# Value projection of groups 1 to 7 as seven block products, with sums formed by GpSimd

**Trace summary.** One profiled execution on the slowest core, in us unless ns is written; L12 is line 12 of the kernel. 1 busy time (PEld: TensorE's weight loads), 2 busy tenths in 40 slices (PEclk: granted clock), 3 DMA queues, 4 the chain that ended last, 5 costly groups with the idle time before them and its releaser, 6 DMA issues.

```text
span 1635.2 us, 27105 instructions
## 1 busy us (share of the span) xinstructions
PE 1610.2 (98%) x9276; PEld 1219.3 (75%) x9276; DVE 748.3 (46%) x1962; ACT 459.2 (28%) x957; POOL 605.0 (37%) x1001
## 2 busy tenths in 40 slices
PE   9999999999999999999999999999999999999996
PEld 6767676766767676766678878787887877888885
DVE  4557566666657575767422323232332333323333
ACT  2515151423325151514111212121212222222222
POOL 1101111111101111011243555555657566667766
PEclk9999999999999999999999999999999999999998
DMA  9631705133241607064598687878797898889981
GB/s 281 214 139 68 254 3 195 62 130 127 87 170 36 220 0 244 1 200 143 182 380 302 220 329 274 325 272 323 289 344 291 307 335 309 323 324 342 341 310 58
DMA packets 165672, 357.84 MB, mean 219 GB/s; under 512 B 37719, under 2 KB 40696, under 8 KB 162681
## 3 DMA queue, kind: packets, MB, share of 16 engines
q1 hardware_dynamic: 131737, 303.11, 52.2%
q0 software_dynamic: 33888, 54.10, 9.2%
HBM read 329.43 MB, written 68.89 MB: 244 GB/s over the span
## 4 chain that ended last, share of the span: by engine, by line
PE 97%; DVE 1%; issue 1%; ACT 0%; POOL 0%; DVEq 0%; ACTq 0%; POOLq 0%
PE ps L1134 31%; PE ps L900 21%; PE ps L1213 13%; PE ps L994 10%; PE ps L928 7%; PE ps L1146 3%; PE ps L981 3%; PE ps L1115 2%; PE ps L958 1%; PE ps L941 1%; PE ps L1039 1%; PE ps L1030 1%; PE ps L885 1%; PE ps L1184 0%; PE ps L1166 0%
## 5 line engine op out<-in xcount | busy, mean ns | idle before, releaser
L387 POOL TENSOR_TENSOR pad<-mhalf 128x1 f32<-128x1 f32 x292 | 107.6, 368 | 882.9 <-DVE vmv L1526 252.2
L1134 PE MATMUL ps<-w_out_sb,w_in_sb 128*128 128x128 f32 (+4 forms) x3072 | 391.6, 287 | 3.3 <-issue 3.3
L1134 PEld LDWEIGHTS ps<-w_out_sb,w_in_sb 128*128 128x128 f32 x3072 | 381.1, 191 | 14.5 <-issue 14.1
L900 PE MATMUL ps<-cols_sb,w_in_sb 128*128 128x256 f32 (+1 forms) x1728 | 359.6, 368 | 0.0
L900 PEld LDWEIGHTS ps<-cols_sb,w_in_sb 128*128 128x128 f32 x1728 | 311.8, 190 | 44.7 <-issue 6.5
L1776 DVE TENSOR_TENSOR w_out_sb<-ps,w_out_sb 128x128 f32<-128x128 f32 (+4 forms) x128 | 39.2, 307 | 349.1 <-ACT w_out_sb L1389 349.0
L1389 ACT ACTIVATE w_out_sb<-ps 128x156 f32<-128x156 f32 (+4 forms) x124 | 35.9, 290 | 442.5 <-PE ps L1134 442.5
L1134 PE MATMUL ps<-w_out_sb,rows_sb 128*128 128x156 f32 (+4 forms) x1024 | 137.3, 287 | 0.0
L1134 PEld LDWEIGHTS ps<-w_out_sb,rows_sb 128*128 128x128 f32 x1024 | 131.2, 191 | 0.0
L994 PE MATMUL ps<-w_out_sb,cols_sb 128*128 128x512 f32 x280 | 122.5, 592 | 0.0
L928 PE MATMUL ps<-w_in_sb,cols_sb 128*128 128x512 f32 x272 | 122.3, 600 | 0.0
(11 more groups left out here) (283 smaller groups left out, 1965.8 us busy)
## 6 DMA issues: line engine op xcount, KB each, us to landing
w_in_sb<-in_w_gate SPq DMA_DIRECT2D x32, 2048.0 KB
w_in_sb<-in_w_up SPq DMA_DIRECT2D x16, 2048.0 KB
w_in_sb<-in_w_down SPq DMA_DIRECT2D x16, 2048.0 KB, 13.1
rows_sb<-in_w_up SPq DMA_DIRECT2D x16, 2048.0 KB
cols_sb<-in_w_down SPq DMA_DIRECT2D x16, 2048.0 KB, 13.2
w_out_sb<-in_w_out SPq DMA_DIRECT2D x28, 1024.0 KB, 6.6
w_out_sb<-w_mixed SPq DMA_DIRECT2D x20, 1024.0 KB, 5.8
rows_sb<-in_x SPq DMA_DIRECT2D x34, 512.0 KB, 4.2
```

What stands on the lines that cost most here:

```text
L387: return eng.tensor_tensor(pad[:, n:n + 1], mhalf[:, 0:1], mhalf[:, 0:1], ALU.mult)
L900: mm = pe.matmul(bank[:, cc * n:(cc + 1) * n], w_in_v[:, k, col:col + P], hT[:, k, 0:n], start=(k == 0), stop=(k == KD - 1))
L1134: mm = pe.matmul(bank[:, m * CH:m * CH + size], w[:, k, f * P:(f + 1) * P], xTm[:, k, 0:size], start=(k == 0), stop=(k == KD - 1))
```

**Timings so far.**

- median of 3 runs: 1637.7 us (1635.54 to 1639.51)
- profiled execution: time / span: 1636.82 us / 1635.2 us
- groups 1 to 7, from the timeline: about 89.6 us each
- busy: TensorE matmul / VectorE / ScalarE / GpSimd: 1610.2 / 748.3 / 459.2 / 605.0 us
- busy in the 89 us from 208 us: TensorE / VectorE / ScalarE / GpSimd: 89.00 / 56.57 / 30.02 / 11.97 us
- DMA share in that stretch / rate: 0.35 / 118 GB/s
- mean granted TensorE clock: 0.994 of full speed

**Reference program.**

```python
h = rms_norm(x, norm1_g)
z = h @ w_in                                   # [tokens, 1024] @ [1024, 2048]
u_a, v_a, x_b, g_b = split(z, 512 columns each)
vn = group_layer_norm(v_a)                     # 4 groups of 128 channels
out_a = u_a * (W_s @ vn + b_s)                 # W_s lower-triangular, inside chunks of 128 frames
xc = causal_conv4(x_b)
a, b = RG-LRU gates from xc;  hseq = scan(a, b)
out_b = hseq * gelu(g_b)
x = x + concat(out_a, out_b) @ w_out
x = x + hier_moe(rms_norm(x, norm2_g))         # 4 groups of 8 experts, top-1 group, top-2 inside
y = rms_norm(x, final_norm_g)
```

**Modification.** In groups 1 to 7 the value projection, a product of 256 x 1024 by 1024 x 512, is cut into 2 x 2 blocks and computed as seven products of 128 x 512 by 512 x 256, four matmuls of 256 columns each, in place of sixteen matmuls of 512 columns. Three of the weight blocks' sums are computed once by GpSimd in group 0 (one more replaces its block in place), stored to DRAM, and loaded again at the end of every group but the last. The sums of the turned inputs are computed by GpSimd at the end of each group. ScalarE copies the first product out of PSUM; VectorE combines the products into the value rows in SBUF, and takes the statistics of both tiles from there, before the second routing choice. After the last of these groups the replaced weight block is loaded again. The semaphores' declarations, and the unchanged branch for the other groups, which is only indented, are cut.

```diff
--- before.py
+++ after.py
@@ -86,6 +86,7 @@
         jobs += [f"h2T{t}a", f"h2T{t}b"] if t < prev else []
     jobs += (["lg0"] if prev else []) + ["v0"] + (["lp1"] if prev > 1 else [])
     jobs += [f"v{t}" for t in range(1, tiles)] + (["lg1"] if prev > 1 else [])
+    jobs += [] if plain else ["v2", "v3"]
     jobs += [f"ga{c}" for c in range(NC)] + ["gg0", "gg1"] + (["pf"] if prev else [])
     jobs += [f"s{t}" for t in range(tiles)] + ["u0", "u1"]
     jobs += [f"xT{j}" for j in range(4)] if ahead else []
@@ -135,6 +136,7 @@
         acc = nc.dram_tensor("acc_rows", [NTOK, DW], F32).ap()
         mixed = nc.dram_tensor("w_mixed", [3, P, 4 * BANK], F32).ap()
         h2_rows = nc.dram_tensor("h2_rows", [NTOK, D], F32).ap()
+        v_sums = nc.dram_tensor("v_weight_sums", [3, P, 4 * G], F32).ap()
         table = nc.dram_tensor("slot_table", [NE * SLOTS + CH, 2], U32).ap()
 
 
@@ -156,8 +158,11 @@
         gate_m = sb("gate_sb", [P, 4, NC, G])
         aT, qT, gt = (gate_m[:, i] for i in range(3))
         sS = xcT
+        v_w = [w_in_v[:, 4 * i:4 * i + 4, DA + G * j:DA + G * j + G] for j in range(2) for i in range(2)]
+        h_k = [hT[:, 4 * i:4 * i + 4, P * j:P * j + P] for i in range(2) for j in range(2)]
         sums = gate_m[:, 3].rearrange("p a b -> p (a b)").rearrange("p (s k n) -> p s k n", s=2, k=4)
         gS = sb("gS", [P, NC, G])
+        h_sum = ri[:].rearrange("p a b c -> p (a b c)").rearrange("p (s k n) -> p s k n", s=4, k=4)
         vn = sb("vn", [P, GT, DA])
         g1b = sb("g1b", [P, D])
         g2b = sb("g2b", [P, D])
@@ -501,6 +514,14 @@
                     if t == 0:
                         wait_full(sp, seg, it, "xT3")
                     load_x(g + 2, t, xa, xa_loaded)
+                if seg == "first":
+                    for i, n in enumerate((1, 2, 4)):
+                        sp.wait_ge(vw_ready, n)
+                        sp.dma_start(v_sums[i], gate_f[:, 4 * G * i:4 * G * i + 4 * G]).then_inc(vw_loaded, 16)
+                if seg == "final":
+                    wait_full(sp, seg, it, "v3")
+                    sp.dma_start(v_w[2], win[:, 0:4, DA + G:2 * DA]).then_inc(v_back, 16)
+
                 def store_x1(t, job):
                     wait_out(sp, seg, it, job)
                     sp.dma_start(rows(acc, g, t)[:, 0:D], xr[:, t]).then_inc(acc_stored[t], 16)
@@ -524,6 +545,9 @@
                     wait_full(sp, seg, it, "p7")
                     load_q(2, quarter(0, 0))
                     store_x1(1, "p7")
+                    if seg == "loop":
+                        for i in range(3):
+                            sp.dma_start(gate_f[:, 4 * G * i:4 * G * i + 4 * G], v_sums[i]).then_inc(vw_loaded, 16)
                 else:
                     for t in range(tiles):
                         store_x1(t, f"o{t}1")
@@ -707,6 +731,29 @@
                 pool.wait_ge(ix_loaded, 16)
                 gather(0, SEQ - G)
 
+            def value_weights():
+
+                pool.wait_ge(cat_ready, 1)
+                pool.wait_ge(h_ready, 1)
+                wait_full(pool, "first", 0, "v1")
+                nc.gpsimd.tensor_tensor(aT, v_w[2], v_w[3], ALU.add).then_inc(vw_ready, 1)
+                pool.wait_ge(vw_ready, 1)
+                nc.gpsimd.tensor_tensor(qT, aT, v_w[0], ALU.subtract).then_inc(vw_ready, 1)
+                nc.gpsimd.tensor_tensor(v_w[2], v_w[0], v_w[2], ALU.subtract).then_inc(vw_ready, 1)
+                pool.wait_ge(vw_ready, 2)
+                nc.gpsimd.tensor_tensor(gt, v_w[1], qT, ALU.subtract).then_inc(vw_ready, 1)
+
+            def input_sums(seg, it, n):
+
+                wait_out(pool, seg, it, "xT3")
+                pool.wait_ge(cat_ready, n)
+                nc.gpsimd.tensor_tensor(h_sum[:, 0], h_k[1], h_k[0], ALU.subtract).then_inc(h_sum_ready, 1)
+                nc.gpsimd.tensor_tensor(h_sum[:, 2], h_k[3], h_k[1], ALU.subtract).then_inc(h_sum_ready, 1)
+                pool.wait_ge(h_sum_ready, 4 * n - 3)
+                nc.gpsimd.tensor_tensor(h_sum[:, 1], h_k[3], h_sum[:, 0], ALU.subtract).then_inc(h_sum_ready, 1)
+                pool.wait_ge(h_sum_ready, 4 * n - 1)
+                nc.gpsimd.tensor_tensor(h_sum[:, 3], h_k[2], h_sum[:, 1], ALU.subtract).then_inc(h_sum_ready, 1)
+
             def group(g, tiles, prev, ahead):
                 if ahead == 0:
                     early_index()
@@ -726,6 +773,11 @@
                     early_rows()
                 for t in range(prev):
                     scatter((g - 1) * GT + t, t)
+                if isinstance(g, int) and g == 0:
+                    value_weights()
+                    input_sums("first", 0, 1)
+                elif ahead == GT:
+                    input_sums("loop", g - 1, g + 1)
                 for t in range(tiles):
                     root(GT + t, squares(g, "x1", t))
                 if prev:
@@ -918,7 +970,11 @@
                 if prev > 0:
                     fold_halves(seg, it, 0)
                 first_use(w1_loaded[1], 16)
-                for t in range(tiles):
+                if seg == "last":
+                    pe.wait_ge(v_back, 16)
+                if seg in ("loop", "final"):
+                    values(seg, it, g)
+                for t in range(0 if seg in ("loop", "final") else tiles):
                     bank = wait_free(pe, seg, it, f"v{t}")
                     for k in range(KD):
                         if t == 1 and prev > 1 and k == 0:
@@ -986,6 +1042,27 @@
                 if ahead:
                     wait_out(pe, seg, it, "xT3")
 
+            def values(seg, it, g):
+
+                def product(bank, lo, lhs, w):
+                    for k in range(4):
+                        mm = pe.matmul(bank[:, lo:lo + G], lhs[:, k, :], w[:, k, :], start=(k == 0), stop=(k == 3))
+                    return mm
+
+                bank = [wait_free(pe, seg, it, f"v{i}") for i in range(2)]
+                product(bank[0], 0, h_k[0], v_w[0]).then_inc(v_one, 1)
+                halves(seg, it, 1)
+                product(bank[1], 0, h_k[2], v_w[1])
+                pe.wait_ge(h_sum_ready, 4 * g)
+                pe.wait_ge(vw_loaded, 48 * g)
+                product(bank[1], G, h_sum[:, 1], qT).then_inc(full(seg, "v1"), 1)
+                fold_halves(seg, it, 1)
+                product(bank[0], G, h_sum[:, 2], v_w[2]).then_inc(full(seg, "v0"), 1)
+                bank = [wait_free(pe, seg, it, f"v{i}") for i in (2, 3)]
+                product(bank[0], 0, h_sum[:, 0], aT).then_inc(full(seg, "v2"), 1)
+                product(bank[1], 0, h_sum[:, 3], v_w[3])
+                product(bank[1], G, h_k[3], gt).then_inc(full(seg, "v3"), 1)
+
             def products(seg, it, g):
 
                 def product(job, lhs, s):
@@ -1280,8 +1357,16 @@
                     ins.then_inc(read(seg, f"xb{p}"), 1)
                 if prev > 0:
                     halves(seg, it, 0)
+                def keep():
+
+                    act.wait_ge(v_one, g)
+                    nc.scalar.copy(gS[:, 0], ps[JOBS.bank(seg, "v0")][:, 0:G]).then_inc(v_kept, 1)
+
+                strassen = seg in ("loop", "final")
                 if prev > 1:
                     h2_columns(seg, it, 1, g - 1, squares(g - 1, "x1", prev - 1) + 1)
+                    if strassen:
+                        keep()
                     halves(seg, it, 1)
 
                 def next_squares():
@@ -1318,6 +1403,8 @@
                     if p:
                         act.wait_ge(q_ready, g + 1)
                         nc.scalar.activation(qT[:, :, 0:n], qT[:, :, 0:n], ACT.Sqrt, scale=-1.0).then_inc(gain_ready, 1)
+                    if strassen and p == 0:
+                        wait_out(act, seg, it, "v3")
                     bank = wait_full(act, seg, it, f"gg{p}")
                     v = bank[:, 0:2 * n].rearrange("p (c n) -> p c n", c=2)
                     nc.scalar.copy(gS[:, 2 * p:2 * p + 2, 0:n], v)
@@ -1516,25 +1603,47 @@
                 if seg == "first":
                     dve.wait_ge(const_dma, 16 * N_CONST)
 
-                for t in range(tiles):
-                    bank = wait_full(dve, seg, it, f"v{t}")
-                    for c in range(NC):
-                        ins = V.bn_stats(vst[:, t, c, :], bank[:, c * P:(c + 1) * P])
-                    link(ins)
-                    carry(dve)
-                    for c in range(NC):
-                        ins = V.bn_aggr(vmv[:, t, c, :], vst[:, t, c, :])
-                    ins.then_inc(var_ready, 1)
-                    dve.wait_ge(vrs_ready, g * GT + t + 1)
-                    for c in range(NC):
-                        ins = V.tensor_scalar(vn[:, t, c * P:(c + 1) * P], bank[:, c * P:(c + 1) * P],
-                                              vmv[:, t, c, 0:1], vrs[:, t, c:c + 1], ALU.subtract, ALU.mult)
-                    ins.then_inc(read(seg, f"v{t}"), 1)
-                    if t == 0 and prev > 1:
-                        choose(seg, it, 1, g - 1)
```

(78 more changed lines are left out.)

**Estimate beforehand.** The prediction took TensorE to bound the kernel in these groups. Its terms were 1637.7 - 12.8 + about 1.5 = 1626.5 us, range 1623 to 1634 us.

**After the run.** New time over old: 0.9943, so faster.

| | before | changed |
|---|---|---|
| median | 1636.32 us (5 runs) | 1626.87 us (5 runs, 1625.48 to 1629.93) |
| ratio, 95% interval | | 0.9943 (0.9932 to 0.9955) |
| profiled execution: time / span | 1636.82 / 1635.2 us | 1627.18 / 1625.6 us |
| one group (first product of the value projection to the next) | 89.60 us | 87.95 us |

What follows compares the result with a forecast made beforehand.

Steps and rivals of the forecast that it cites:

- TensorE bounds these groups: Groups 1 to 7: TensorE never stands idle in a whole group's chain of waits, each row starting where the last ends.
- 1.83 us less a group, 12.8 us in all: Value projection on TensorE: 14.09 us a group falls to 12.26 us, over seven groups.
- 56 records of 0.219 us, 12.26 us: New value projection: seven products of four float32 matmuls, two records each, at the rate of 256-column matmuls.
- VectorE's chain leaves 0.8 us of slack, with 0.2 us of stall a group: Next rows' scaling: 1.93 us slack, TensorE 1.83 us sooner, VectorE 0.7 us sooner; 0.8 us left, 0.2 us stall allowed.
- GpSimd's sums fall where it is idle, so they cost nothing: Input sums fall behind the scatters in GpSimd's idle time; weight sums have over 14 us to land.
- the way to a slower kernel: VectorE's added work 3 us over estimate, or GpSimd's sums slowing VectorE: scaled rows over 2 us late, about 1642 us; slower 0.05.
- The allowance of 1.5 us: Added to the forecast sum as about 1.5 us, with 0.2 us of stall allowed a group.

**Why the prediction held, and which of its terms did not.**

The prediction was 1626.5 us (1623 to 1634); 1626.87 us was measured. Main cause of the outcome: in groups 1 to 7 TensorE works without a gap, and the change gives it fewer columns (seven eighths of them in the value projection). The value projection of a group went from 14.09 to 12.45 us and the group from 89.60 to 87.95 us. With one of the seven products computed twice, a group took 89.69 us and the whole kernel 1637.72 us, as slow as before the change (1636.95 us beside it). The group is the firmer of the two figures, for that kernel also had the slow scalings of group 0 described below, and 2.74 us less behind the groups than the first profile of the kernel before.

**TensorE bounds these groups: right.** The chain of waits stays on TensorE throughout groups 1 to 7, before and after.

**1.83 us less a group, 12.8 us in all: right in kind, 0.19 us a group too large.** It is 1.64 us, 11.5 us in all. The term that was mis-sized is the new projection, forecast as 56 records of 0.219 us, 12.26 us; it measured 12.45 us. The forecast took the rate from an uninterrupted stretch and compared it with the old sum, which holds the breaks. In the new one the last 32 records run at 6.99 / 32 = 0.218 us, but the first 8 at 1.81 / 8 = 0.226 and the next 16 at 3.65 / 16 = 0.228 us, around the routing matmuls. Old stretches show the same: 6.95 / 16 = 0.434 us uninterrupted, 3.63 / 8 = 0.454 us behind the 16 routing matmuls. What is lost behind those 16 is a fixed time rather than a slower rate: with 24 records in that stretch instead of 16 it took 5.38 us, and both are some 0.17 us more than the records at 0.217 us.

**VectorE's chain leaves 0.8 us of slack, with 0.2 us of stall a group: wrong, on the careful side.** No stall shows in these groups, and the slack is 1.75 us. The normalised rows were expected 13 us behind the last product and came 12.42 us behind it, the gate's multiply 14.6 and 13.70 us: its idle time of 3.38 us before the change took up the added work almost entirely, and VectorE's later chain moved forward with TensorE.

**GpSimd's sums fall where it is idle, so they cost nothing: right in groups 1 to 6, wrong in group 0.** This is the step that failed; the forecast named sums that slow VectorE only as the way to a slower kernel, and then in every group. GpSimd was idle in group 0, but VectorE was not: the first weight sum began 0.17 us after VectorE began its two scalings of the next rows. They took 4.58 us instead of 2.48. TensorE, which waits for them, lost 1.74 us (it turned the rows at 74.79 us in a kernel with the overlap and at 73.05 us without, with like starts; its waits there were 1.69, 2.10 and 2.50 us in three profiles with the overlap and 0, 0.69 and 0.77 us in three without). With the weight sums moved behind the scalings alone, these took 2.48 us again and the kernel 1623.67 us. Of that gain of 3.2 us over 1626.87 us the scalings explain about 1.7 us; the rest lies behind the groups and is not shown to come from the move.

**The sum.** Seven groups and the slow scalings give -11.5 + 1.7 = -9.8 us, beside -9.45 us measured, and -9.95 us when the changed kernel was timed again. The forecast was -12.8 + 1.5 = -11.3 us (its terms add up to 1626.4 us, written as 1626.5): of the 3.0 us that were lost from the 12.8, the mis-sized projection takes 1.3 us and the weight sums 1.7 us, and the stalls that the 1.5 us stood for nothing. That the time itself fits within 0.4 us is in part luck: the gain was forecast 1.85 us too large, and the kernel before came out at 1636.32 us with five runs, 1.38 us under the 1637.7 us that the forecast started from. The allowance of 1.5 us, too, was meant for stalls that did not come and happened to be near what the slow scalings took from TensorE. In the first profiles of the two kernels two more differences happen to cancel: the changed kernel began its first projection 1.54 us later, and its part behind the groups was 1.50 us shorter; in the second profiles neither shows.

**What to carry to other kernels.**

Where one engine has no gap, less work on it is worth nearly its full time (here 1.64 us a group, where an eighth of 14.09 us is 1.76 us), even if three other engines together get several times as much to do; read the slack of the longest side chain relative to that engine, for the chain moves forward with it. That an engine is idle does not make its work free: look at what the engine beside it does in that stretch, above all at an elementwise instruction of VectorE that reads two tensors from SBUF and that TensorE waits for. When a sequence is cut into shorter ones with other matmuls between, compare stretches with breaks to stretches with breaks.

**What the runs showed of the hardware.**

In group 0 VectorE's scalings and GpSimd's sums took turns by whole instructions; they did not each run at half speed. The summary of the two scalings in the second profile of the changed kernel, above, gives 1.28 us for the first and 3.44 us for the second; the timeline of GpSimd in it:

```profile
69.50 3.39 POOL L739 TENSOR_TENSOR gate_sb<-w_in_sb 128x1024 f32<-128x1024 f32 x1 [3.23 <-DVE cols_sb L1715]
72.97 3.26 POOL L741 TENSOR_TENSOR gate_sb<-gate_sb,w_in_sb 128x1024 f32<-128x1024 f32 x1
```

The first scaling ran from 69.34 us in 1.28 us, no longer than without GpSimd beside it. The sum begun at 69.50 us ended 2.27 us after that scaling, near the 2.35 us that such a sum takes alone. The second scaling, from 70.5 us, ended 1.1 us after that sum, at 73.98 us, near its own 1.2 us. The next sum, from 72.97 us, ended 2.25 us after the second scaling. Instructions of VectorE with a PSUM operand were not slowed beside GpSimd: the two that drain u_a in group 0 took 1.27 us together beside the sums, and 1.28 us in the kernel before.

The Trainium skill, "SBUF — State Buffer", section "SBUF: two separate sides", calls the pair of ports of VectorE and GpSimd an exclusive lock, held for the whole instruction by whichever comes first, for a VectorE instruction with two SBUF inputs against a GpSimd one that reads SBUF. These durations agree with that: each instruction ended about its own length after the one that it met.

The first matmuls of an execution vary: the four broadcast matmuls of the start took 3.78 us in one profile of the changed kernel and 1.98 us in the other, with records of 1056 ns (median) against 588 ns in the kernel before, and the first projection began at 14.42 us instead of about 13. The granted clock from 5.5 to 7.5 us reads 1.00 in both profiles, so what slowed them is left open.

The granted clock of TensorE fell for a short time behind the groups in some executions and not in others, in the same place and behind the same work: in the 10 us that begin 16 us after the start of the sample rows' output projection it was 0.83 in three of the six profiles, with 0.50 (the level of 1.2 GHz) in the 2 us from 775.85 us of the first profile of the changed kernel, and 1.00 in the other three. In the 4 us ahead of the fall TensorE was busy for 3.2 us in all six. The 48 matmuls there took 7.23 us where it fell and 5.61 us where it did not. The kernel before has one profile of each kind.
